# A fused RWKV-7 layer on eight cores: the group norm's tail split over two engines, and the conversion of w_in shared with ScalarE

## The diff under test

It has two parts that are written out, and one that goes along with them.

- Group norm's end (`gfin`): VectorE ran eight operations of 128x128 (for each pair of heads a multiply-add with the gain and the bonus, then an addition of the bias and a multiplication by the gate). Now ScalarE applies gain and bias with four activations (Identity with a scale and a bias for each partition), and VectorE adds the bonus and multiplies by the gate in two operations of 128x512.
- w_in: in each block VectorE converts chunks 0 to 4 and ScalarE chunks 5 to 7. The loads of the blocks are pieces of SyncE's order instead of a sequence ahead of it, and the small loads between them stand at other places. The conversion of g_lora_up moves from the first group of small conversions to the second.
- The tables `SHIFT` and `LATER` hold new offsets for almost all pieces of every engine, so the order within the lists differs throughout the kernel. They are left out below, apart from a few lines.

```diff
-        DVE_WI = steps("dve_wi", ["c"]); DVE_WL = ...
+        DVE_WI = steps("dve_wi", ["c"]); ACT_WI = steps("act_wi", ["c"]); DVE_WL = ...
-        PE_GATE = steps("pe_gate", ["g"]); DVE_FIN = steps("dve_fin", [f"{k}{hp}" for hp in range(4) for k in "sg"])
+        PE_GATE = steps("pe_gate", ["g"]); DVE_FIN = steps("dve_fin", ["s3", "g3"]); ACT_GN = steps("act_gn", [f"n{hp}" for hp in range(4)])
...
     LATER["DVE"]
-                ("wi", 0): 0.915, ("wi", 1): -9.198, ("wi", 2): -6.585, ("wi", 3): -1.176, ("wi", 4): -1.703, ("wi", 5): 0.921, ...
+                ("wi", 0): 1.458, ("wi", 1): -10.313, ("wi", 2): -12.961, ("wi", 3): -0.114, ("wi", 4): -3.137, ("wi", 5): -1.252, ...
     LATER["SP"]
+                ("wi", 0): -18.834, ("wi", 1): -7.475, ("wi", 2): -1.448, ("wi", 3): -12.254, ("wi", 4): -9.801, ("wi", 5): -9.919, ("wi", 6): -8, ("wi", 7): -8, ("wi", 8): -6.86,
...
@@ sync_program
-            for b, c0 in enumerate(BLOCKS):
-                if b >= 3:
-                    sp.wait_ge(*DVE_WI.at(b - 3, "c"))
-                sp.dma_start(out=stgw[b % 3][:], in_=w_in_d[:, c0:c0 + WB]...).then_inc(d_stg[b % 3].sem, 16)
-                ... (the small loads after blocks 0, 1, 3 and 6; then bhrows, pool_s, two chunks of w_out)
+            def fetch_block(b):
+                sp.dma_start(out=stgw[b % 3][:], in_=w_in_d[:, BLOCKS[b]:BLOCKS[b] + WB]...).then_inc(d_stg[b % 3].sem, 16)
+            fetch_block(0)
+            sp.dma_start(out=stgp3[1][:, :], in_=lora12_d[:, :]).then_inc(d_stp[1].sem, 16)
+            fetch_block(1)
+            ...
+            fetch_block(2)
             for p in ORDERS["SP"]:
+                if kind == "wi" and i < 6:
+                    sp.wait_ge(*DVE_WI.at(i, "c")); sp.wait_ge(*ACT_WI.at(i, "c"))
+                    fetch_block(i + 3)
+                    ...
@@ vector_program
                 elif kind == "wi":
-                    for c in range(8):
+                    for c in range(5):
                         o = dve.tensor_scalar(out=WIN[:, c, BLOCKS[i]:BLOCKS[i] + WB], in0=stgw[i % 3][:, c, :], scalar1=G1(c), scalar2=None, op0=ALU.mult)
...
                 elif kind == "gfin":
                     pb = h4(PS[B.bank(p)][:, :])
-                    dve.wait_ge(*DVE_VAR.at(i, "t1"))
+                    dve.wait_ge(*DVE_CB.at(i, "cb"))
+                    dve.tensor_tensor(out=T1[:], in0=T1[:], in1=Cb[i % 2][:], op=ALU.add)._wait_ge(*ACT_GN.at(i, "n3")).then_inc(DVE_FIN.sem, 1)
                     if i >= 2:
                         dve.wait_ge(*PE_OUT.at(i - 2, "o1"))
-                    for hp in range(4):
-                        dve.scalar_tensor_tensor(out=T1[:, hp, :], in0=T1[:, hp, :], scalar=LNG8(hp), in1=Cb[i % 2][:, hp, :], op0=ALU.mult, op1=ALU.add)...
-                        if hp == 0:
-                            dve.wait_ge(*PE_GATE.at(i, "g"))
-                        dve.scalar_tensor_tensor(out=mixT[i % 2][:, hp, :], in0=T1[:, hp, :], scalar=LNBc(hp), in1=pb[:, hp, :], op0=ALU.add, op1=ALU.mult)...
+                    dve.wait_ge(*PE_GATE.at(i, "g"))
+                    dve.tensor_tensor(out=mixT[i % 2][:], in0=T1[:], in1=pb, op=ALU.mult)._wait_ge(*DVE_FIN.at(i, "s3")).then_inc(DVE_FIN.sem, 1)
@@ scalar_program
+                if kind == "wi":
+                    for c in range(5, 8):
+                        o = act.activation(out=WIN[:, c, BLOCKS[i]:BLOCKS[i] + WB], in_=stgw[i % 3][:, c, :], func=AF.Copy, scale=G1(c))
+                        ...
+                elif kind == "gfin":
+                    for hp in range(4):
+                        act.activation(out=T1[:, hp, :], in_=T1[:, hp, :], func=AF.Identity, scale=LNG8(hp), bias=LNBc(hp))._wait_ge(*DVE_VAR.at(i, "t1")).then_inc(ACT_GN.sem, 1)
```

More of the change, by code:

```diff
@@ L374, in build_program @@
         DVE_LOAD = steps("dve_load", [f"pd{i}" for i in range(3)])
-        DVE_WI = steps("dve_wi", ["c"]); DVE_WL = steps("dve_wl", ["l12a", "l12b", "glo", "poolw"] + [f"rko{hp}" for hp in range(4)])
+        DVE_WI = steps("dve_wi", ["c"]); ACT_WI = steps("act_wi", ["c"]); DVE_WL = steps("dve_wl", ["l12a", "l12b", "glo", "poolw"] + [f"rko{hp}" for hp in range(4)])
         DVE_WO = steps("dve_wo", ["c"])
@@ L570, in build_program @@
[L570 to L576, removed]
@@ L582, in build_program @@
[L582 to L590, removed]
@@ new lines, in build_program @@
+            ("gbn", 0): -0.099,
+            ("gf", 0): 1.831,
+            ("gfin", 0): 0.034,
+            ("gsq", 0): 0.374,
+            ("gvar", 0): -0.024,
+            ("h2", 0): -0.373, ("h2", 1): -0.32, ("h2", 10): 1.299, ("h2", 11): 0.256, ("h2", 12): -0.663, ("h2", 13): -1.273, ("h2", 14): -3.679, ("h2", 15): 0.097, ("h2", 16): 0.099, ("h2", 2): 2.387, ("h2", 3): -1.366, ("h2", 4): -0.116, ("h2", 5): -0.434, ("h2", 6): -0.02, ("h2", 7): -1.111, ("h2", 8): -0.997, ("h2", 9): -0.712,
+            ("kk", 0): 0.007, ("kk", 1): 0.04, ("kk", 2): -0.009, ("kk", 3): -0.053,
@@ new lines, in build_program @@
+            ("neu", 0): -0.05, ("neu", 1): 0.009, ("neu", 2): 0.035, ("neu", 3): -0.037, ("neu", 4): -0.111, ("neu", 5): 0.193,
+            ("norm", 0): -0.012, ("norm", 1): 0.04,
+            ("out", 0): -0.076,
+            ("plt", 0): 0.316,
+            ("pre", 0): 0.023, ("pre", 1): -0.156, ("pre", 2): -0.184, ("pre", 3): 0.157,
+            ("rs", 0): 12.031, ("rs", 1): 5.85, ("rs", 2): -0.265, ("rs", 3): 1.286,
+            ("s_bh", 0): 0.07,
+            ("s_gn", 0): 0.872,
+            ("s_kk", 0): 0.144,
@@ new lines, in build_program @@
+            ("s_lora", 0): 0.407,
+            ("s_norm", 0): -0.544,
+            ("s_out", 0): 0.765,
+            ("s_pmix", 0): 3.218,
+            ("s_pool", 0): 0.376,
+            ("s_sig", 0): 0.487,
+            ("s_st1", 0): -0.318, ("s_st1", 1): -0.234, ("s_st1", 2): -0.019, ("s_st1", 3): 0.098, ("s_st1", 4): -0.347, ("s_st1", 5): -0.378, ("s_st1", 6): -0.41, ("s_st1", 7): 0.84,
+            ("s_st2", 0): 0.018, ("s_st2", 1): -0.071, ("s_st2", 2): 0.092, ("s_st2", 3): -0.072, ("s_st2", 4): 0.735, ("s_st2", 5): 0.947, ("s_st2", 6): 0.371, ("s_st2", 7): 1.747,
@@ new lines, in build_program @@
+            ("s_tok", 0): 0.327, ("s_tok", 1): -0.027, ("s_tok", 2): -0.675, ("s_tok", 3): 0.199, ("s_tok", 4): -0.169,
+            ("s_tr", 0): 0.178,
+            ("s_yT", 0): 0.218,
+            ("s_z", 0): 0.438,
+            ("sa", 0): 0.073, ("sa", 1): -0.003,
+            ("sig", 0): 0.026, ("sig", 1): 0.301, ("sig", 2): 0.01, ("sig", 3): 0.215,
+            ("tr", 0): 0.333,
+            ("ts", 0): 0.112, ("ts", 1): 0.022, ("ts", 10): -0.211, ("ts", 11): -0.067, ("ts", 12): -0.522, ("ts", 13): 0.262, ("ts", 2): -0.69, ("ts", 3): -0.089, ("ts", 4): 0.388, ("ts", 5): -0.105, ("ts", 6): -0.032, ("ts", 7): 0.19, ("ts", 8): -0.175, ("ts", 9): -0.08,
@@ new lines, in build_program @@
+            ("wl", 0): -4.213, ("wl", 1): -11.825,
+            ("wo", 0): 1.37, ("wo", 1): 3.325, ("wo", 2): -0.965, ("wo", 3): 0.085, ("wo", 4): -1.475, ("wo", 5): 0.594, ("wo", 6): -1.535, ("wo", 7): 0.086,
+            ("x", 0): 0.099, ("x", 1): 0.095,
+            ("xl", 0): 2.016, ("xl", 1): -0.108, ("xl", 10): 10.296, ("xl", 11): 0.744, ("xl", 12): -1.097, ("xl", 13): 1.142, ("xl", 14): -4.686, ("xl", 15): -0.048, ("xl", 2): 0.683, ("xl", 3): 0.174, ("xl", 4): -2.271, ("xl", 5): -2.397, ("xl", 6): -1.417, ("xl", 7): -1.215, ("xl", 8): 5.96, ("xl", 9): -5.805,
@@ L643, in build_program @@
+                ("neu", 0): -0.033, ("neu", 1): -0.006, ("neu", 2): -0.011, ("neu", 3): -0.005, ("neu", 4): 0.093, ("neu", 5): -0.109,
+                ("norm", 0): -0.04, ("norm", 1): -0.034,
+                ("out", 0): 0.011,
+                ("plt", 0): -0.191,
                 ("pre", 0): -0.187, ("pre", 1): 0.586, ("pre", 2): -1.567, ("pre", 3): -3.498,
@@ L647, in build_program @@
                 ("s_lora", 0): 0.061,
-                ("s_norm", 0): -0.066,
-                ("s_out", 0): -0.091,
-                ("s_pmix", 0): -0.117,
-                ("s_pool", 0): 0.05,
+                ("s_norm", 0): -0.156,
+                ("s_out", 0): 0.132,
+                ("s_pmix", 0): -0.04,
+                ("s_pool", 0): 0.029,
                 ("s_sig", 0): 0.146,
@@ L665, in build_program @@
-                ("ups", 0): -0.56, ("ups", 1): -0.265, ("ups", 2): -0.315, ("ups", 3): -0.035,
+                ("sa", 0): 0.197, ("sa", 1): 0.097,
+                ("sig", 0): 0.108, ("sig", 1): -0.13, ("sig", 2): 0.043, ("sig", 3): -0.109,
+                ("tr", 0): 0.057,
+                ("ts", 0): -0.22, ("ts", 1): 0.094, ("ts", 10): 0.122, ("ts", 11): 0.096, ("ts", 12): 0.283, ("ts", 13): -0.146, ("ts", 2): 0.205, ("ts", 3): 0.005, ("ts", 4): -0.418, ("ts", 5): 0.127, ("ts", 6): -0.128, ("ts", 7): -0.065, ("ts", 8): 0.029, ("ts", 9): -0.304,
@@ L691, in build_program @@
-                ("neu", 0): -0.467, ("neu", 1): -0.008, ("neu", 2): -0.051, ("neu", 3): -0.017, ("neu", 4): 0.295, ("neu", 5): -0.094,
```

(107 more changed lines are left out.)

274 lines of the change are left out of this document (112 added, 162 removed).

## What the kernel has to compute

```python
proj = rmsnorm(x, norm1_g) @ w_in                  # [T, 2304]; norm1_g is folded into w_in on the chip
pool_out = pool_mixer(proj[..., :512])             # causal window means, per-group map
r, k, v, zw, za, zg = split(token_shift(proj[..., 512:]))
g = sigmoid(zg) @ g_lora_up
y = rwkv7_scan(r, w, k, v, -kk, kk * a)            # state 64 x 64, 8 heads
y = ((y - mu) * rsqrt(var + GN_EPS)) * ln_x_g + ln_x_b      # group norm per head
y = (y + bonus) * g                                # bonus = sum(r * k * r_k) * v
x = x + concat(pool_out, y) @ w_out
x = x + square(relu(rmsnorm(x, norm2_g) @ w_up)) @ w_down
out = rmsnorm(x, norm_f_g)
```

## Baseline

| | |
|---|---|
| time, median of 3 runs | 1038.12 us (1036.39 to 1041.58) |
| time of the profiled execution | 1037.79 us |
| its span (slowest of 8 cores, 1024.8 to 1036.2) | 1036.2 us |
| TensorE busy in the span | 928.3 us, 90% |
| VectorE busy | 640.5 us, 62% |
| ScalarE busy | 533.7 us, 52% |
| GpSimd busy | 184.2 us, 18% |

### Profiler output for the unedited kernel

The page is one execution under the profiler, slowest core; times in us unless marked ns, Lnnn a source line. Parts: engine busy times, 40 slices in busy tenths (PEclk is TensorE's granted clock), DMA queues, the critical chain, the costliest instruction groups (busy, mean ns, idle before and its releaser), DMA issues.

```text
span 1036.2 us, 28798 instructions; the slowest of 8 cores (1024.8 to 1036.2 us)
## 1 busy us (share of the span) xinstructions
PE 928.3 (90%) x11824; PEld 541.6 (52%) x11824; DVE 640.5 (62%) x1306; ACT 533.7 (52%) x1094; POOL 184.2 (18%) x247
## 2 busy tenths in 40 slices
PE   2579689898887999999768999999999999999997
PEld 1355556566564667667454444444454444444443
DVE  3783899789799897979674444434324442323376
ACT  3566968688685878877455332231232113222264
POOL 0330344345236334324010000000000000000000
PEclk9679989899999999999999999999999999999999
DMA  8962321310303221011555562333412311010024
GB/s 242 248 171 68 104 68 57 110 44 23 101 26 111 86 94 43 25 44 54 170 187 178 169 199 65 102 94 120 133 56 68 102 41 53 29 41 21 22 112 175
DMA packets 38315, 99.94 MB, mean 96 GB/s; under 512 B 5372, under 2 KB 15514, under 8 KB 38170
## 3 DMA queue, kind: packets, MB, share of 16 engines
q1 hardware_dynamic: 38186, 98.11, 30.0%
HBM read 78.71 MB, written 19.85 MB: 95 GB/s over the span
## 4 chain that ended last, share of the span: by engine, by line
PE 65%; DVE 10%; issue 8%; DMA 7%; ACT 6%; POOL 2%; SPq 1%; POOLq 0%; DVEq 0%; ACTq 0%
PE ps L1454 21%; PE ps L1434 20%; PE ps L1235 5%; PE ps L1415 4%; PE ps L1192 2%; DMA stgm<-w_up 2%; DMA stgw<-w_in 1%; DVE WIN L1541 1%; PE ps L1328 1%; PE ps L1309 1%; PE ps L1316 1%; DMA stgp<-g_lora_up 1%; PE ps L1394 1%; PE ps L1253 1%; DMA stgm<-w_down 1%
## 5 line engine op out<-in xcount | busy, mean ns | idle before, releaser
L1434 PE MATMUL ps<-H2T,WUP 128*128 128x512 bf16 x1024 | 229.4, 380 | 0.0
L1454 PE MATMUL ps<-WDN,actT 128*128 128x512 bf16 x1024 | 227.5, 379 | 0.9 <-ACT WDN L1789 0.9
L1891 ACT ACTIVATE rl<-ps 128x512 bf16<-128x512 f32 x128 | 74.5, 595 | 256.0 <-PE ps L1434 145.1
L1434 PEld LDWEIGHTS ps<-H2T,WUP 128*128 128x128 bf16 x1024 | 100.1, 98 | 119.9 <-issue 2.2
L1454 PEld LDWEIGHTS ps<-WDN,actT 128*128 128x128 bf16 x1024 | 99.4, 98 | 119.7 <-issue 1.0
L1658 DVE TENSOR_TENSOR actT<-rl 128x512 bf16<-128x512 bf16 x128 | 52.4, 422 | 150.2 <-PE ps L1454 90.6
L1672 DVE SCALAR_TENSOR_TENSOR X<-ps,rs,X 128x512 f32<-128x512 f32 x128 | 92.7, 747 | 80.2 <-PE ps L1454 80.0
L1235 PE MATMUL ps<-hT,WIN 128*128 128x257 bf16 x896 | 126.5, 291 | 17.4 <-DVE WIN L1541 7.9
L1235 PEld LDWEIGHTS ps<-hT,WIN 128*128 128x128 bf16 x896 | 87.2, 103 | 43.6 <-issue 11.8
L1821 ACT ACTIVATE TMP<-ps,pder 128x256 f32<-128x256 f32 x112 | 52.4, 475 | 57.4 <-PE ps L1235 57.4
L1603 DVE TENSOR_TENSOR QB<-ps,QB 128x512 bf16<-128x512 f32 x80 | 54.7, 684 | 15.7 <-PE ps L1328 15.7
(11 more groups left out here) (260 smaller groups left out, 1632.1 us busy)
## 6 DMA issues: line engine op xcount, KB each, us to landing
stgm<-w_up SPq DMA_DIRECT2D x32, 512.0 KB, 4.3
stgm<-w_down SPq DMA_DIRECT2D x32, 512.0 KB, 4.3
stgw<-w_in SPq DMA_DIRECT2D x9, 1024.0 KB, 12.0
xin<-x SPq DMA_DIRECT2D x16, 512.0 KB, 5.8
xo<-x SPq DMA_DIRECT2D x16, 512.0 KB, 4.0
x<-xo SPq DMA_DIRECT2D x16, 512.0 KB, 3.8
X<-x SPq DMA_DIRECT2D x16, 512.0 KB, 6.4
y<-X SPq DMA_DIRECT2D x16, 512.0 KB, 2.7
```

The source lines that it names most:

```text
L1434: o = pe.matmul(pb[:, :], lhsT=WUP[fb % 2][:, c, fc * 128:(fc + 1) * 128], rhs=H2T[g][:, c, :], start=(c == 0), stop=(c == 7))
L1454: o = pe.matmul(pb[:, :], lhsT=actT[:, fc, k * 128:(k + 1) * 128], rhs=WDN[fb % 2][:, fc, dh * 512:(dh + 1) * 512], start=(fc == 0), stop= ...
L1891: act.activation(out=rl[o % 2][:, :], in_=PS[B.bank(p)][:, :], func=AF.Relu)._wait_ge(*PE_UP.at(o, "p")).then_inc(ACT_UP.sem, 1)
```

## A guess before measuring

TensorE was taken to set the end, so only its shorter waits give time: -5 (norm's end) + 2 (ScalarE) - 4 (start) = -7 us, so 1031 us, range 1020 to 1041 us.

## Timing with the edit

Change in run time: -0.85%.

The changed kernel took 1030.17 us (median of 10 runs) against 1038.42 us before: a ratio of 0.9915, 95% interval 0.9898 to 0.9933. That is 0.85% faster, within the range that was given (1020 to 1041 us) and 0.8 us from the forecast of 1031 us. In the profiled executions the spans of the eight cores went from 1024.8 to 1036.2 us to 1019.8 to 1027.0 us. Ratios compare the fast executions of two kernels, while a median in us takes in the slow ones too, so the two can differ slightly.

A forecast was written before the change was run, and what follows sets the result against it.

The forecast's parts named there:

- TensorE sets the end, and only shorter waits can give time: Whole kernel: TensorE has no gaps in the MLP, idles 31.7 us from 140 to 480 us; gains come only as shorter waits.
- The norm's edit gives 5 us through VectorE: Group norm's end in the mixer: 23.5 us leave VectorE in 16 tiles, a fifth counted as gained, 5 us.
- ScalarE gives back 2 us: Mixer: ScalarE's longer list and the extra handover cost 2 us of the gain.
- The bound of 1.7 us a tile: Group norm's end: ScalarE's four 128-column activations, each under 0.418 us, add at most 1.7 us a tile, 27 us in all.
- The start gives 4 us: w_in's conversion: 27 of 72 chunks (9.9 us) leave VectorE, blocks ready 1.1 us sooner; DMA engines at 87% allow 4 us.
- The new order moves the time by a few us: All engines' lists: the new order could move the time a few us either way, which widens the range.
- The way to the other side: Recurrence and chunk matrices: ScalarE's evictions become what is waited for, +13 us less 5, 1046 us; slower by over 0.5%: 0.12.

## Looking back

### Why the prediction was right, and which of its steps were not

The main cause is the group norm's end, together with the order that fits it. With the new order kept and the eight VectorE operations put back, the kernel took 1045.5 us instead of 1030.2, TensorE's waits for VectorE in the mixer rose from 20.4 to 38.0 us (all its waits from 42.8 to 49.2 us), and its mean granted clock fell from 0.974 to 0.968. In the order of before the same edit made the kernel slower, 1053.1 us, because ScalarE's four activations of a tile hold up its evictions for the recurrence: TensorE's waits for these rose from 5.8 to 19.1 us, and fell to 6.3 us when the activations were left out (1038.3 us). The new order with the old code took 1047.8 us, against 1039.1 us of the kernel before beside it. So neither half gains alone, and the two together gain 8 us. What stays open is how much of the 15 us is a misfit of the old norm with an order that was made for the new one.

**TensorE sets the end, and only shorter waits can give time: right as to where, but not the whole.** The MLP takes as long as before (469.7 and 469.2 us from its first to its last up projection), and 10 us of the gain lie between the first and the last output projection (421.0 to 411.0 us). But TensorE's waits there are only 5.0 us shorter (47.8 to 42.8 us). Its granted clock rose with it, from 0.970 to 0.974 in the mean of the whole span, by an estimate another 4 us (0.4% of 1030 us). A long wait is paid for twice, since the clock falls to 1.2 GHz for some us behind it; the prediction had no term for that.

**The norm's edit gives 5 us through VectorE: the wrong size.** The prediction took a fifth of 23.5 us of VectorE's time. The time that left was 19.9 us (45.6 us in the trace before, 25.7 after), since the wide addition took 0.918 us on average instead of 0.683. In the order of before that addition does take 0.683 us; in the new one GpSimd's work falls on it (see the last section). But each us of it was worth about half a us in the new order: 13.3 us put back by cutting the two operations into eight cost 5.5 to 6.3 us, 26.3 us put back with the old operations cost 15.3 us. In the order of before, with the activations left out, 23 us less of it gave nothing clear of noise (a ratio of 1.0003). So the worth of VectorE's time is set by the order, and the fifth had no row behind it. VectorE was also said to fall from 87% to about 80% of the mixer and fell to 85% (290.0 of 340 us): besides the dearer addition, the work of all 16 tiles had been taken out of a window that holds 11 or 12 of them.

**ScalarE gives back 2 us: a size that depends on the place.** Leaving out the four activations of a tile gained about 13 us in the old order and 1.6 to 3.8 us in the new one, with intervals that overlap there. The work is the same 26 us. The bound of 1.7 us a tile held for the engine's busy time (26.2 us in 16 tiles, 1.64 us each) though its reason didn't: 64 activations of 128 columns took 0.485 us each, more than the 0.418 us of the 256-column activation that the bound came from, and only their overlap brings four of them under it. The 256-column one takes a constant scale and no gain or bias from memory, while these take both from a column of 128 values. The Trainium skill, page "ScalarE: Activation LUTs", section "What ACT_TABLE_LOAD costs", gives about 186 ns plus 0.833 ns a column, and about 93 ns for each such pointer operand. By it two pointers and 128 columns come to an estimated 479 ns; the trace agrees, with 485 ns. ScalarE's share of the mixer rose to 84%, as forecast.

**The start gives 4 us: right where it was looked for, mostly gone at the end.** With VectorE converting all of w_in the first output projection began at 160.9 us, with the conversion shared at 156.4. Yet the time changed by 1.2 us only, 1031.4 to 1030.2 us, which the runs don't tell from nothing. The loads bound this stage, as the prediction said: in the new order VectorE idled 10.2 us for them with all of the conversion (4.2 us in the order of before) and 12.5 us with its share of it, by the median core. In the order of before the shared conversion was a loss: the last conversion began at 69.8 us, and the kernel with both edits took 1062.6 us, with the norm's edit alone 1053.1. The step that failed is taking a stage's gain as the kernel's: the mixer behind took 411.0 us instead of 409.3, and some was lost after it. Where exactly the rest went is not settled.

**The new order moves the time by a few us: the step that missed most.** It was treated as noise around the sum. By itself it cost 8.7 us (1047.8 against 1039.1 us), and it turned the norm's edit from a loss of 13 us into a gain of 15.

**The way to the other side, ScalarE becoming the engine waited for at 1046 us,** is what happened when the edit was put into the old order (1053.1 us). The mechanism was real, and the new order keeps it smaller: TensorE's waits for ScalarE's evictions in the recurrence are 8.6 us in the changed kernel and 19.1 us there, though those for all of ScalarE's results doubled here too, from 9.2 to 19.0 us.

That the total came out 1 us from the forecast is luck, since the sum's errors cancelled: the norm's edit was worth three to five times its term, the order cost what had been put at nothing, and most of the start's term didn't reach the end. What of the new order matters, ScalarE's list or TensorE's and VectorE's, wasn't taken apart.

### What to carry to other kernels

When engines run fixed lists, price an edit together with the order that comes with it: here the edit alone cost 13 us, the order alone 9, and both together gained 8. Before moving work to an engine with idle time, look at which of its results another engine waits for, since 26 us of ScalarE's work cost 13 us in one order and at most 4 in the other. Don't count a fixed share of the time taken from a busy engine: VectorE was busy 87% of the mixer, and 23 us less of its work gave nothing in one order, while about half of it came back in the other. Take the price of an operation from one with the same kinds of operands, and look at what runs beside it: the same addition took 0.68 us in one order and 0.92 us in the other.

### What the runs showed of the hardware

The wide addition reads two tensors from SBUF. It takes 0.68 us when GpSimd is idle, and 0.73 to 1.12 us when a GpSimd operation is under way as it starts (11 of 16 in the changed kernel). VectorE's and GpSimd's timelines of the changed kernel around one of each (start us, us, engine and line):

```profile
410.23 1.08 DVE L1631 TENSOR_TENSOR T<-T,Cb 128x512 f32<-128x512 f32 x1
...
439.69 0.68 DVE L1631 TENSOR_TENSOR T<-T,Cb 128x512 f32<-128x512 f32 x1
```

```profile
410.03 0.72 POOL L1967 TENSOR_TENSOR KF<-Kb,KF 128x256 f32<-128x256 f32 x1
410.83 1.06 POOL L1975 TENSOR_TENSOR RKB<-Rb,KF 128x256 bf16<-128x256 f32 x1
...
437.99 0.87 POOL L1999 TENSOR_TENSOR Mf<-Mt,WC 128x260 f32<-128x260 f32 x1 [6.42 <-DVE Mt L1615]
```

At 410 us GpSimd is busy for 1.0 of the 1.08 us; at 439.69 us it has been done for 0.8 us. All five additions without any overlap took 0.67 or 0.68 us. The multiplication beside it, which reads one of its tensors from PSUM, took 0.686 to 0.689 us in all 16 tiles.

What counts is which engine began first. With the norm's edit alone in the order of before, five of the 16 additions have a GpSimd operation beside them that began 0.02 to 0.22 us later. These additions took 0.68 or 0.69 us, and the GpSimd operation 1.05 to 1.25 us instead of its median of 0.73 us. In four of them the last 0.13 us of an earlier GpSimd operation also fall on the start, without effect. One of them (VectorE, then GpSimd):

```profile
249.42 0.68 DVE L1625 TENSOR_TENSOR T<-T,Cb 128x512 f32<-128x512 f32 x1
```

```profile
249.64 1.06 POOL L1963 TENSOR_TENSOR RKB<-Rb,KF 128x256 bf16<-128x256 f32 x1
```

The Trainium skill, page "SBUF — State Buffer", section "SBUF: two separate sides", says that a VectorE operation with two SBUF inputs and a GpSimd operation that reads SBUF share a port, as an exclusive lock that goes to whichever starts first; the traces agree, and of VectorE's two operations only the one with two SBUF inputs stretches.

TensorE's granted clock falls after a stretch in which it had little to do. With the old norm in the new order, core 0 (us, then busy us of TensorE, its weight loads, VectorE, ScalarE and GpSimd, clock, DMA share, GB/s):

```profile
234.00:236.00 2.00, 1.92 (x58) 1.36 (x57) 1.96 (x5) 1.95 (x6) 1.84 (x3) 1.00 0.00 0
236.00:238.00 2.00, 0.57 (x11) 0.25 (x10) 1.93 (x5) 1.88 (x6) 1.50 (x4) 0.97 0.01 4
238.00:240.00 2.00, 1.47 (x8) 1.04 (x9) 1.93 (x6) 0.60 (x1) 0.00 (x0) 0.50 0.04 8
240.00:242.00 2.00, 2.00 (x68) 1.53 (x68) 1.45 (x4) 1.03 (x3) 0.00 (x0) 0.68 0.00 0
242.00:244.00 2.00, 2.00 (x44) 1.13 (x36) 1.76 (x4) 1.94 (x6) 0.00 (x0) 1.00 0.00 0
```

TensorE was busy for 0.57 us of the two before 238 us and then ran at 0.50, which is 1.2 GHz, for two us and more, though it was busy again. From 140 to 480 us the mean clock of the eight cores was 0.976 before, 0.989 in the changed kernel and 0.968 with the old norm in the new order. That shorter waits raise the clock is read from the traces; no run changed the clock by itself.
